# Front stage of a hybrid decoder step: transposes ahead of blocks, three channel tiles by token blocks, squares to their own buffers, diagonal matrices made first

**Trace summary.** One profiled execution on the slowest core, in us unless ns is written; L12 is line 12 of the kernel. 1 busy time (PEld: TensorE's weight loads), 2 busy tenths in 40 slices (PEclk: granted clock), 3 DMA queues, 4 the chain that ended last, 5 costly groups with the idle time before them and its releaser, 6 DMA issues.

```text
span 1157.0 us, 18748 instructions; the slowest of 8 cores (1136.7 to 1157.0 us)
## 1 busy us (share of the span) xinstructions
PE 1031.2 (89%) x5978; PEld 491.8 (43%) x6082; DVE 745.0 (64%) x893; ACT 590.7 (51%) x1100; POOL 178.5 (15%) x278
## 2 busy tenths in 40 slices
PE   3579958989797878799899879999999999999997
PEld 2245533444343434344344434444444444444443
DVE  3669996768686878665799655555555555422224
ACT  4648864555655747453476445555555555221111
POOL 3430100211211212120232201111111110000001
PEclk9789987878788989999999989999999999999999
DMA  8545400212211423176989533333333333233322
GB/s 240 142 57 73 66 2 2 30 27 41 29 31 28 83 47 64 20 126 191 306 287 310 167 88 56 55 55 56 56 56 56 55 55 56 91 116 110 110 93 75
DMA packets 55430, 104.46 MB, mean 90 GB/s; under 512 B 22855, under 2 KB 24887, under 8 KB 55303
## 3 DMA queue, kind: packets, MB, share of 16 engines
q1 hardware_dynamic: 39351, 72.29, 20.6%
q0 software_dynamic: 15984, 30.97, 17.4%
HBM read 103.47 MB, written 26.99 MB: 113 GB/s over the span
## 4 chain that ended last, share of the span: by engine, by line
PE 72%; DVE 10%; ACT 6%; issue 6%; DMA 4%; POOL 2%; ACTq 0%; DVEq 0%; SPq 0%; POOLq 0%
PE Fa L905 4%; PE Fb L905 3%; PE Fe L905 3%; PE Fc L905 3%; PE Fh L905 3%; PE Fd L905 3%; PE Fg L905 3%; PE Ff L905 3%; PE Rc L905 3%; PE Rb L905 3%; PE Ra L905 3%; PE Rd L905 3%; PE Fg L1304 2%; PE Rc L1065 2%; PE Fb L1304 2%
## 5 line engine op out<-in xcount | busy, mean ns | idle before, releaser
L1702 DVE SCALAR_TENSOR_TENSOR p5acca<-p5rawa,c_cwf,p5acca 128x512 f32<-128x512 f32 x60 | 45.1, 751 | 47.4 <-ACT p5acca L1327 43.9
L1702 DVE SCALAR_TENSOR_TENSOR p5accc<-p5rawc,c_cwf,p5accc 128x512 f32<-128x512 f32 x58 | 43.6, 751 | 41.8 <-ACT p5accc L1327 38.8
L1702 DVE SCALAR_TENSOR_TENSOR p5accb<-p5rawb,c_cwf,p5accb 128x512 f32<-128x512 f32 x58 | 43.6, 751 | 40.3 <-ACT p5accb L1327 37.3
L1327 ACT ACT_TABLE_LOAD x35 | 44.9, 1283 | 17.1 <-DMA p1xa<-xp 5.1
L1055 PE MATMUL SG<-Rhi,lst_b 128*128 128x512 bf16 x58 | 21.4, 448 | 34.8 <-ACT Mbb L1327 19.5
L768 POOL TENSOR_SCALAR rs<-ss 128x2 f32<-128x2 f32 (+1 forms) x17 | 7.1, 415 | 282.5 <-ACT yn L1327 282.4
L1327 ACT ACTIVATE p6ja<-p6ya 128x1024 bf16<-128x1024 f32 (+1 forms) x9 | 9.5, 1056 | 69.6 <-DVE p6ya L1699 69.6
L1327 ACT ACTIVATE p6jb<-p6yb 128x1024 bf16<-128x1024 f32 x8 | 8.5, 1057 | 62.6 <-DVE p6yb L1699 62.6
L823 POOL TENSOR_TENSOR hT<-hT,dec_all 128x1024 f32<-128x1024 f32 x15 | 31.8, 2119 | 29.5 <-ACT hTb L1327 29.5
L1327 ACT ACTIVATE yn<-t 128x512 bf16<-128x512 f32 x32 | 19.8, 621 | 32.2 <-DVE t L1696 32.1
L1702 DVE SCALAR_TENSOR_TENSOR p2accc<-p2rawc,c_cwx,p2accc 128x2048 f32<-128x2048 f32 x12 | 28.2, 2349 | 9.9 <-ACT p2accc L1327 9.1
(11 more groups left out here) (780 smaller groups left out, 2693.5 us busy)
## 6 DMA issues: line engine op xcount, KB each, us to landing
wd<-w_down_t POOLq DMA_DIRECT2D x22, 256.0 KB, 6.6
ssm_s<-oba SPq DMA_DIRECT2D x8, 512.0 KB, 5.9
ssm_s<-obb SPq DMA_DIRECT2D x8, 512.0 KB, 5.6
y_p<-p6oa SPq DMA_DIRECT2D x8, 512.0 KB, 2.9
y_p<-p6ob SPq DMA_DIRECT2D x8, 512.0 KB, 2.9
wo_fa<-w_out_t SPq DMA_DIRECT2D x6, 512.0 KB, 5.9
p4xa<-xp SPq DMA_DIRECT2D x6, 512.0 KB, 5.8
x_d<-p4ya SPq DMA_DIRECT2D x6, 512.0 KB, 4.6
```

Source lines behind the costliest of these rows:

```text
L1327: e.activation(out=out, in_=in_, func=func, **kw).then_inc(sem, 1)
L1702: e.scalar_tensor_tensor(out=out, in0=in0, scalar=scalar, in1=in1, op0=ALU.mult, op1=op1).then_inc(sem, 1)
```

**Starting point.**

| what | value |
|---|---|
| median of three runs | 1147.06 us |
| profiled execution, its own time | 1158.14 us |
| span of that execution (core 6, the slowest) | 1157.0 us |
| other cores, span | 1136.7 to 1154.5 us |
| TensorE busy over the span | 1031.2 us (89%) |
| VectorE busy over the span | 745.0 us (64%) |
| TensorE busy in each 10 us of 20 to 70 us | 7.49, 5.58, 4.17, 6.39, 6.93 |
| granted TensorE clock there, as a share of full speed | 1.00, 0.71, 0.84, 0.77, 0.66 |
| VectorE busy in each 10 us of 80 to 180 us | 3.02, 9.79, 9.69, 9.59, 9.79, 9.79, 9.69, 9.79, 9.69, 6.55 |
| TensorE busy in each 10 us of 150 to 190 us | 8.22, 2.93, 2.08, 10.00 |

**Reference program.**

```python
u = rms_norm(x, norm_mix_w)                       # x: 2048 + 16 rows per core, 1024 wide
z, xbc, dt_raw, g_b, g_c, h = jnp.split(u @ w_in, SPLITS, axis=-1)
xbc, new_ssd_conv = causal_dwconv(xbc, st_ssd_conv, ssd_conv_w, ssd_conv_b)   # 4 taps
xbc = jax.nn.silu(xbc)
...
y = y + ssd_d[:, None] * xs                       # the skip: what diagD is for
```

**Patch.**

`front_places` gives the order of the PSUM banks; the channel tiles that are computed by token blocks are 0, 1 and 2 now. TensorE transposes tile i and then, from i = 4, does one block of the group of four tokens tiles before. Squares go to two buffers `p1j` of their own, and the wait for the transpose moves to the scaling on VectorE. GpSimd makes `diagD` ahead of the first inverse root, with a semaphore of its own for `c_d`, whose load goes ahead of `c_nmix`; the weight tiles are issued behind the inverse roots of x tiles 0, 1, 2 and 9.

```diff
+        self.p1j = ring("p1j", 2, [128, 1024], BF16)
...
+EARLY = [[0, 2, 1], [0, 2, 1], [0, 2, 1], [0, 1, 2], [0, 1, 2]]
...
-        out.extend([("x", 0, nb), ("x", 1, nb)])
+        out.extend([("x", m, nb) for m in EARLY[nb]])
     out.append(("dt", 0, 0))
-    for m in range(2, 12):
+    for m in range(3, 12):
...
-TAPS_AT = {8: (0, 0), 9: (1, 0), 12: (0, 1), 13: (1, 1), 16: (0, 2), 17: (1, 2)}
+TAPS_AT = {6: (0, 0), 8: (1, 0), 10: (0, 1), 12: (1, 1), 14: (0, 2), 16: (1, 2)}
...
     x_tile(0)
+    e.dma_start(out=b.c_d[:], in_=d.d_h).then_inc(s.d_skip, 16)
     e.dma_start(out=b.c_nmix[:], in_=d.nmix_bc).then_inc(s.d_norm, 16)
... (GpSimd)
     for j in range(3):
-        if j < 2:
-            xbc_tile(j)
         e.memset(b.p2raw[j][:, 0:3], 0.0).then_inc(s.l_p2z, 1)
+    e.wait_ge(s.d_skip, 16)
+    e.wait_ge(s.v_const, 1)
+    e.tensor_tensor(out=b.diagD[:], in0=b.ident_b[:].unsqueeze(1).to_broadcast([128, 16, 128]),
+                    in1=b.c_d[:].unsqueeze(2).to_broadcast([128, 16, 128]), op=ALU.mult).then_inc(s.l_const, 1)
     for i in range(NT):
...
-        if i == 8:
-            xbc_tile(2)
-        if i == 10:
+        if i in (0, 2, 1, 9):
+            xbc_tile({0: 0, 1: 2, 2: 1, 9: 3}[i])
+        if i == 11:
             e.dma_start(out=b.wdt[:], in_=d.w_dt).then_inc(s.d_wdt, 16)
-        if i == 12:
-            xbc_tile(3)
-    e.wait_ge(s.d_const, 16 * 9)
-    e.wait_ge(s.v_const, 3)
-    e.tensor_tensor(out=b.diagD[:], ...)
... (TensorE)
-    for nb in range(5):
-        for i in range(4 * nb, min(4 * nb + 4, NT)):
-            x_to_features(i)
-        xbc_block(0, nb)
-        xbc_block(1, nb)
+    for i in range(NT):
+        x_to_features(i)
+        if 4 <= i < NCH and i % 4 < 3:
+            xbc_block(EARLY[i // 4 - 1][i % 4], i // 4 - 1)
+    for nb in range(3, 5):
+        for m in EARLY[nb]:
+            xbc_block(m, nb)
     dt_rows()
...
-    for it in range(2, 15):
+    for it in range(3, 15):
... (ScalarE)
+        if i >= 2:
+            e.wait_ge(s.a_p1sq, i - 1)
         if i >= 3:
-            e.wait_ge(s.p_p1T, i - 2)
             e.wait_ge(s.l_p1r, 2 * (i - 3) + 1)
-        act(b.p1n[i % 3][0:n, :], b.p1x[i % NX1][0:n, :], AF.Square, ...)
+        act(b.p1j[i % 2][0:n, :], b.p1x[i % NX1][0:n, :], AF.Square, ...)
...
+    for i in range(NT + 1):
+        if i < NT:
+            x_squares(i)
+        if i >= 3 and i % 2 == 1:
+            x_to_features(i - 2)
+        nb, turn = divmod(i - 6, 4)
+        if 0 <= nb < 3 and turn < 3:
+            m = EARLY[nb][turn]
+            xbc_block(m, nb)
+            if m < 2:
+                first_tap_block(m, nb)
+    for m in EARLY[3]:
+        xbc_block(m, 3)
+        if m < 2:
+            first_tap_block(m, 3)
+        else:
+            first_tap(m)
+    for m in EARLY[4]:
+        xbc_block(m, 4)
... (VectorE)
             e.wait_ge(s.l_p1r, 2 * it + 2)
+            if it >= 3:
+                e.wait_ge(s.p_p1T, it - 2)
             scaled(b.p1n[it % 3][0:n, :], ...)
```

More of the change, by code:

```diff
@@ L321, in __init__ @@
         self.gate = sem("gate")
+        self.d_skip = sem("d_skip")
         self.d_const, self.d_raws, self.d_pass, self.d_norm = sem("d_const"), sem("d_raws"), sem("d_pass"), sem("d_norm")
@@ L578, in sync_program @@
         x_tile(i)
-    for o, i in ((b.c_cwx, d.cw_xbc), (b.c_cbx, d.cb_xbc), (b.c_dtb, d.dtb_bc), (b.c_nssd, d.nssd_f), (b.c_d, d.d_h),
+    for o, i in ((b.c_cwx, d.cw_xbc), (b.c_cbx, d.cb_xbc), (b.c_dtb, d.dtb_bc), (b.c_nssd, d.nssd_f),
                  (b.c_alog, d.alog_bc), (b.c_cws, d.cw_sc), (b.c_cwf, d.cw_ffn), (b.c_cbf, d.cb_ffn)):
@@ L790, in pool_program @@
         power(rows(i), b.p1r[i % 3], s.l_p1r)
-        if i == 8:
-            xbc_tile(2)
-        if i == 10:
+        if i in (0, 2, 1, 9):
+            xbc_tile({0: 0, 1: 2, 2: 1, 9: 3}[i])
+        if i == 11:
             e.dma_start(out=b.wdt[:], in_=d.w_dt).then_inc(s.d_wdt, 16)
-        if i == 12:
-            xbc_tile(3)
-    e.wait_ge(s.d_const, 16 * 9)
-    e.wait_ge(s.v_const, 3)
-    e.tensor_tensor(out=b.diagD[:], in0=b.ident_b[:].unsqueeze(1).to_broadcast([128, 16, 128]),
-                    in1=b.c_d[:].unsqueeze(2).to_broadcast([128, 16, 128]), op=ALU.mult).then_inc(s.l_const, 1)
     for m in range(4, 12):
@@ L928, in xbc_block @@
             wait_tile(e, s, m)
-        if m < 2:
+        if m < 3:
             wait_x_normed(e, s, 4 * nb + 4 if nb < 4 else NT)
@@ L1332, in x_squares @@
         e.wait_ge(s.d_x[i % NX1], 16 * (i // NX1 + 1))
+        if i >= 2:
+            e.wait_ge(s.a_p1sq, i - 1)
         if i >= 3:
-            e.wait_ge(s.p_p1T, i - 2)
             e.wait_ge(s.l_p1r, 2 * (i - 3) + 1)
-        act(b.p1n[i % 3][0:n, :], b.p1x[i % NX1][0:n, :], AF.Square, s.a_p1sq, accum_out=b.p1s[i % 3][0:n, 0:1])
+        act(b.p1j[i % 2][0:n, :], b.p1x[i % NX1][0:n, :], AF.Square, s.a_p1sq, accum_out=b.p1s[i % 3][0:n, 0:1])
     def x_to_features(i):
@@ L1362, in first_tap_block @@
         if m + nb == 0:
-            e.wait_ge(s.d_const, 16 * 9)
+            e.wait_ge(s.d_const, 16 * 8)
         if nb == 0:
@@ L1368, in first_tap_block @@
             scale=b.c_cwx[:, m, 0:1])
[L1370 to L1381, removed]
     def first_tap(m):
@@ L1392, in first_tap @@
             scale=b.c_cwx[:, m, 0:1])
+    for i in range(NT + 1):
[17 more added lines that the diff above has]
+        xbc_block(m, 4)
+    e.wait_ge(s.p_p2b, p2_place_dt() + 1)
+    act(b.dt_tok[:].rearrange("p c h -> p (c h)"), ps.p2b[p2_place_dt() % 6][:, 0:NT * 16], AF.Copy, s.a_p2b)
     def xbc_silu(m):
@@ L1426, in scalar_program @@
     for it in range(2, 14):
-        if it < 12:
+        if 2 < it < 12:
             for nb in range(5):
```

**Estimate beforehand.** The prediction took TensorE's start of tile 3 to set the front stage's end, with a DVE-bound run of fixed length behind it. 7.5 + 7 = 14.5 us, carried to the end, gave 1133 us, range 1126 to 1142 us.

**Effect.** Faster: a run takes 1.1% less time than it did.

The changed kernel takes 1136.65 us (median; four runs), where the kernel before took 1149.15 us in four runs. The ratio is 0.9893 with a 95% interval of 0.9865 to 0.9921, so 12.3 us faster, with 9 to 16 us in the interval.

What follows compares the result with a forecast made beforehand.

Steps and rivals of the forecast that it cites:

- VectorE's taps and copies at the end of the front stage run without a gap: Front stage, about 87 us to the gate near 176 us: VectorE busy 9.6 to 9.8 us in every 10, length kept.
- Tile 2's four large blocks leave the place before tile 3: 7.5 us: TensorE between tile 1's last token block and tile 3: some 6.4 instead of 13.9 us, so 7.5 us gained.
- Freeing the stage in which x comes in: 7 us: While x comes in, a group of four tiles goes from 14.4 to about 12 us; three groups give 7 us.
- VectorE's 10.8 us of work: Per group of x, once unlocked: four scalings (4.8), two copies (1.2), two tap blocks (4.8) on VectorE hold TensorE.
- TensorE waits twice for 4.3 us because squares wait for transposes that stand behind blocks: Stage where x comes in: the claimed cause of TensorE's two 4.3 us waits, to be unlocked by the change.
- The diagonal matrices, made first, free 3.3 us of a scaling that is off the path: Front: no loss that first loads don't hide; 3.3 us of the 4.55 us scaling freed, off the path.
- The way to no gain that it feared: Late weight tiles and three 3.5 us half-clock blocks per group put x's end near 75 us: 1147 us; within 0.5% 0.09.

**Why the prediction was right, and where its steps missed.**

The prediction said 1133 us, 14.1 us faster, in a range of 1126 to 1142 us. The kernel takes 1136.65 us, 12.3 us faster by the ratio. Side and range are right. Taken step by step:

**VectorE's taps and copies at the end of the front stage run without a gap, so the run behind tile 2's taps keeps its length, and the gain is what TensorE's tile 3 gains.** The result holds, the reason only in part. Tile 3 came 11.6 us earlier and the mixer 10.8 us, and behind the mixer's start the kernel took 971 to 973 us in every version that was run. But tile 2's taps on VectorE start 15.8 us earlier (70.8 in place of 86.6 us, medians over the cores), and the run from there to the mixer grew from 89.7 to 94.5 us: VectorE waits some 3.2 us for the transposes that TensorE does behind tile 3's blocks, and 1.0 us for tile 3's first tap. Counted from TensorE's start of tile 3 it is 92.7 us before and 93.3 us after. That these two are nearly equal is in part luck: before, VectorE set the pace from tile 2's taps on; now TensorE's tile 3 does.

**Tile 2's four large blocks leave the place before tile 3: 7.5 us.** Right in size: from the last group's first block to tile 3 it was 19.1 us and is 11.9 us, 7.1 us less. But as a gain of its own, which the sum made of it, it was wrong. With tile 2 moved into the token blocks and nothing else, the kernel took 1151.1 us, 0.22% *more* than before: each group of four tiles of x went from 14.1 to 15.95 us. TensorE idles in each group there, 4.27 us at a stretch, but this idle time is a wait for work that itself waits for the blocks. It stays, and the third block is added to it.

**Freeing the stage in which x comes in: 7 us.** The mis-sized term. It measured 4.5 us: the last group's first block came at 60.1 in place of 64.6 us. The prediction took a group from 14.4 to 12 us; it went from 14.1 to 12.7 us. It named VectorE's 10.8 us of work as what holds a group. In the trace VectorE is not full there: in 20 to 64 us its waits add up to 8.8 us. ScalarE waits 3.6 us in each group for the first block, in front of the square of the next tile. ScalarE's timeline of the changed kernel, one group:

```profile
35.51 1.05 ACT L1330 ACTIVATE p1ja<-p1xa 128x1024 bf16<-128x1024 f32 x1
...
40.26 0.60 ACT L1330 ACTIVATE p2rawa<-p2bd 128x512 f32<-128x512 f32 x1 [3.61 <-PE p2bd L906]
40.95 0.81 ACT L1330 ACTIVATE p2acca<-p2rawa,c_cbx,c_cwx 128x512 f32<-128x512 f32 x1
41.67 1.04 ACT L1330 ACTIVATE p1jb<-p1xb 128x1024 bf16<-128x1024 f32 x1
```

and TensorE's, the same group:

```profile
33.53 0.96 PE L917 MATMUL p2T<-ident_b,p1nb 128*128 128x128 bf16 x8 [2.32 <-DVE p1nb L1715]
35.73 1.01 PE L917 MATMUL p2T<-ident_b,p1nc 128*128 128x128 bf16 x8 [1.24 <-ACT xnT L1330]
36.54 3.62 PE L906 MATMUL p2bd<-xnT,wraa 128*128 128x512 bf16 x8
39.95 0.85 PE L917 MATMUL p2T<-ident_b,p1na 128*128 128x128 bf16 x8
40.64 1.89 PE L906 MATMUL p2be<-xnT,wrac 128*128 128x512 bf16 x8
```

The first block takes 3.6 us, at the lower of the two clock levels, behind two waits; the next takes 1.9 us. With the evictions one step later in ScalarE's program, and the tap blocks on VectorE with them, a group fell to 11.7 us and the kernel to 1133.45 us (ratio 0.9862), close to the group of 12 us and the 1133 us that were forecast. How much of these 3 us is ScalarE's order and how much VectorE's is open.

**TensorE waits twice for 4.3 us because squares wait for transposes that stand behind blocks; buffers of their own unlock them.** The loop was real, but it did not close over the squares. The first of the two waits, in the kernel before, on ScalarE, GpSimd, VectorE and TensorE:

```profile
35.02 1.04 ACT L1327 ACTIVATE p1nb<-p1xa 128x1024 bf16<-128x1024 f32 x1
```

```profile
37.38 1.06 POOL L772 TENSOR_TENSOR p1rb<-p1rb,mhalf 128x1 f32<-128x1 f32 x1
```

```profile
42.21 0.69 DVE L1730 COPY xnT<-p2T 128x1024 bf16<-128x1024 bf16 x1 [2.98 <-PE p2T L916]
42.82 2.45 DVE L1702 SCALAR_TENSOR_TENSOR p2accb<-p2rawb,c_cwx,p2accb 128x512 f32<-128x512 f32 x3
45.19 1.28 DVE L1702 SCALAR_TENSOR_TENSOR p1nb<-p1xa,p1rb,c_nmix 128x1024 bf16<-128x1024 f32 x1
```

```profile
46.83 0.61 PE L916 MATMUL p2T<-ident_b,p1nb 128*128 128x128 bf16 x8 [4.27 <-DVE p1nb L1702]
```

The tile that TensorE waits for was squared by 36.2 us and had its inverse root by 38.4 us. It was scaled only at 45.19 us, because VectorE, in its fixed order, first had to do a copy that waited 2.98 us for a transpose behind TensorE's blocks, and then a tap block. The second wait looks the same: squared by 51.2 us, scaled at 59.55 us, behind a copy that waited 3.16 us. Some squares did wait for transposes too, up to 1.8 us, but for these two tiles that was not the wait that ended last. So buffers for the squares could not help: with the transposes interleaved and the squares back in the old buffers the kernel took 1137.5 us, ratio 0.9895, as fast as with both. What unlocks VectorE's copies is the order on TensorE. Their waits in 20 to 64 us (total, times, longest) in the kernel before, and in the changed kernel with four transposes before three blocks again (1149.3 us, ratio 0.9997, the whole gain gone):

```profile
DVE xnT L1730 <- PE p2T L916: 11.3, 3, 5.1
```

```profile
DVE xnT L1743 <- PE p2T L917: 17.4, 3, 6.8
```

In the changed kernel itself VectorE's copies do not wait for a transpose there at all.

**The diagonal matrices, made first, free 3.3 us of a scaling that is off the path.** Wrong. Off the path it was before: the transposes of the short tile 16 stood behind the last group's large blocks. The change puts them in front. With the matrices made late and the rest of the change kept, the kernel took 1141.7 us (ratio 0.9936): VectorE's last scaling took 4.48 us beside GpSimd's product of 3.60 us in place of 1.27 us, and TensorE waited 4.78 us for it. So making them first gives back some 5 us in the new order. The prediction read the path in the old order of the program, and left this out of its sum.

**The way to no gain that it feared: weight tiles that come late, and three blocks per group at half clock.** It did not come about. The first block started at 21.8 us, 0.5 us earlier than before, and in the group above one block of three ran at the lower clock.

**The main cause of the 12.3 us:** interleaving the transposes with the blocks on TensorE. It takes the transposes out from behind the blocks, so that VectorE's copies no longer wait for them (11.3 us in 20 to 64 us before, nothing after) and x is scaled while TensorE computes. It carries the gain together with the third tile, which fills the idle time so freed: the third tile alone -2.5 us (slower), all but the third tile +4.5 us, all but the interleaving +0.3 us, everything +12.3 us. The effects don't add up. That the total came out near the forecast is in part luck: the x stage gave 2.5 us less than its term, and the early diagonal matrices, which the sum had at nothing, kept some 5 us that the new order would have lost.

**What to carry to other kernels.**

Work that is moved into a stage is free only where the stage has idle time on that engine *outside* its loop of waits: look at what closes the loop before you count the idle time. To find that, follow one tile through all engines and note when each step is done: a step that is done 9 us before the next begins is not what holds it, however long its own waits are. When a buffer is doubled to break a wait, follow the next instruction on each engine too; if it waits for the same producer, a change of that producer's order is what helps. And when a change reorders a program, judge "off the path" in the new order.

**What the runs showed of the hardware.**

- A VectorE operation with two SBUF inputs that starts beside a GpSimd product hardly moves until that ends: 4.48 us against 1.27 us for the same instruction, with the product running from 58.98 us for 3.60 us. The product ends (58.98 + 3.60) - 59.18 = 3.4 us after the scaling starts, and the scaling 1.1 us later. The Trainium skill's page "SBUF — State Buffer", section "Who interferes with whom", says that a VectorE instruction with two SBUF inputs contends with a GpSimd instruction that reads SBUF, over an exclusive lock; the trace agrees.
- After waits of 2.3 and 1.2 us with short transposes between them, a block of eight 512-column products ran in 3.6 us and the next in 1.9 us; the granted clock is 0.68 of full speed over 30 to 40 us. From the start of the block to the start of the next instruction it is 3.41 us (36.54 to 39.95) and 1.73 us (40.64 to 42.37), which is 426 and 216 ns for each product: the lower and the upper of the two levels, 1.2 and 2.4 GHz. "TensorE: Matmul & The Clock Gate" of the Trainium skill, section "Wait — 56ns, not 53.3ns?", gives 426.7 ns from start to start at 1.2 GHz and 215.7 ns at 2.4 GHz; the trace agrees with both.
